# Taking the last token tile of a row-wise product by column halves, with a signal after each half

## The diff under test

In `split_rows`, for all products but ple_gate, the last token tile is computed for columns 0 to 511 first (nine matmuls: three rows of weights by three parts), and then for columns 512 to 1023. The first half ends with a new semaphore, `y_half`, the second with `y_full` as before. The signals `ring_used` of the first two of these three rows of weights are given in the second half. In `out_product` the last matmul of the left half of each tile now signals `y_half` too, and the last weights of the left half are released by `y_half` and not by `ring_used`. ScalarE's square of a tile's left half waits for the left half alone, where there is a signal for it (tile 3 of r = 0, 1, 4, 6; all tiles of r = 3 and 5), and its square of the right half waits for `y_full`. The number of instructions that compute is the same.

```diff
+        def first_half(r, tt):
+            if r in (3, 5):
+                return y_half, {3: 2, 5: 7}[r] + tt + 1
+            if tt == TT - 1:
+                return y_half, {0: 1, 1: 2, 4: 7, 6: 12}[r]
+            return y_full, 4 * r + tt + 1
+
+        HALF_FREE = {"h_out": 6, "d_out": 11}
...
-                    if name in outs and 2 * i + j == ROWS[name] - 1:
+                    if name in HALF_FREE and 2 * i + j == KD // 2 - 1:
+                        unit_free.append((y_half, HALF_FREE[name]))
+                    elif name in outs and 2 * i + j == ROWS[name] - 1:
                         unit_free.append(outs[name])
...
             def y_squares(r, tt):
-                act.wait_ge(*((eg_ready, 2 * (tt + 1)) if r == 2 else (y_full, 4 * r + tt + 1)))
+                act.wait_ge(*((eg_ready, 2 * (tt + 1)) if r == 2 else first_half(r, tt)))
                 if r:
                     act.wait_ge(yr_ready, 4 * r)
                 for h in range(1 if r == 2 else 2):
+                    if h:
+                        act.wait_ge(y_full, 4 * r + tt + 1)
...
-                def products(k, tt, wh, wl):
+                def products(k, tt, wh, wl, halves=range(2)):
...
-                        for h in range(2):
+                        for h in halves:
...
-                tail = []
+                tail = [None] * 3
                 for tt in range(TT):
+                    by_half = tt == TT - 1 and name != "ple_gate"
                     if tt == TT - 1 and turn is not None:
                         turn_tile(turn, 0)
-                    for k in range(nk - 3, nk):
-                        if tt == 0:
-                            x_ready_for(k)
-                            tail.append(unit(name, k))
-                        ins = products(k, tt, *tail[k - nk + 3])
-                        if k == nk - 1:
-                            ins.then_inc(s_last, 1)
-                        elif tt == TT - 1:
-                            ins.then_inc(ring_used, 1)
+                    for halves in ((0,), (1,)) if by_half else (range(2),):
+                        for i, k in enumerate(range(nk - 3, nk)):
+                            if tt == 0:
+                                x_ready_for(k)
+                                tail[i] = unit(name, k)
+                            ins = products(k, tt, *tail[i], halves)
+                            if k == nk - 1:
+                                ins.then_inc(y_half if by_half and halves[0] == 0 else s_last, 1)
+                            elif tt == TT - 1 and halves[-1] == 1:
+                                ins.then_inc(ring_used, 1)
...
                     ins = m.matmul(b[:, :], xl, wh, start=False, stop=(k == KD - 1))
-                if tts[-1] == TT - 1 and j:
+                    if half == 0 and k == KD - 1:
+                        ins.then_inc(y_half, 1)
+                if tts[-1] == TT - 1 and j and u != KD // 2 - 1:
                     ins.then_inc(*((ring_used, 1) if u < KD - 1 else (y_full, 1)))
```

More of the change, by code:

```diff
@@ L465, in program @@
         tp_full, ht_act, ht_vec = sem("tp_full"), sem("ht_act"), sem("ht_vec")
-        y_full, yss_ready, yr_ready = sem("y_full"), sem("yss_ready"), sem("yr_ready")
+        y_full, y_half, yss_ready, yr_ready = sem("y_full"), sem("y_half"), sem("yss_ready"), sem("yr_ready")
         t_full, x_ready, gain_in = sem("t_full"), sem("x_ready"), sem("gain_in")
```

## The computation

```python
def _rmsnorm(x, g):
    y = xf * lax.rsqrt(jnp.mean(xf * xf, axis=-1, keepdims=True) + EPS)
    return (y * g.astype(jnp.float32)).astype(x.dtype)
...
x = x + _rmsnorm(merged @ w_o[i], g_post_mix[i])              # r = 0: w_o
h = _rmsnorm(x, g_pre_ffn[i])
u = _causal_dwconv(h @ w_up[i], w_conv[i], b_conv[i])
a, v = u[..., :D_FF], u[..., D_FF:]
x = x + _rmsnorm((jax.nn.gelu(a) * v) @ w_down[i], g_post_ffn[i])   # r = 1: down
gate = jax.nn.sigmoid((x @ w_ple_gate[i]).astype(jnp.float32))
x = x + _rmsnorm(e * gate, g_ple[i])                          # r = 2: ple_gate
...
h = h + rms_norm(mix, a_norm_post[a])      # r = 3: h_out, r = 5: d_out (mix ends in @ w_out)
ff = squared_relu_mlp(rms_norm(h, mlp_norm_pre[layer]), mlp_w_up[layer], mlp_w_down[layer])
h = h + rms_norm(ff, mlp_norm_post[layer]) # r = 4: down0, r = 6: down1
```

## The kernel as it stood

| | before |
|---|---|
| time, median of 3 runs | 2162.66 us (2158.92 to 2163.47) |
| the profiled execution: its own time / its span | 2161.84 us / 2160.1 us |
| PE busy | 2093.6 us (97%), 10814 matmuls |
| DVE busy | 1056.7 us (49%) |
| ACT busy | 828.9 us (38%) |
| POOL busy | 280.3 us (13%) |
| PE's share of the chain that ended last | 91% |
| mean granted TensorE clock | 0.995 |

### Its profile

One profiled execution on the slowest core, in us unless ns is written; L12 is line 12 of the kernel. 1 busy time (PEld: TensorE's weight loads), 2 busy tenths in 40 slices (PEclk: granted clock), 3 DMA queues, 4 the chain that ended last, 5 costly groups with the idle time before them and its releaser, 6 DMA issues.

```text
span 2160.1 us, 27021 instructions
## 1 busy us (share of the span) xinstructions
PE 2093.6 (97%) x10814; PEld 1721.1 (80%) x10814; DVE 1056.7 (49%) x1762; ACT 828.9 (38%) x1521; POOL 280.3 (13%) x337
## 2 busy tenths in 40 slices
PE   7999999999999999899999999999999999999998
PEld 6977556888887877788887888888877778888887
DVE  4432846565555343666656533433554556334333
ACT  4144845353333233423233422322445554223222
POOL 8300000010000000223323100000343201000000
PEclk9999999999999999999999999999999999999999
DMA  6335511323332222221121223222243212322222
GB/s 157 82 106 95 69 40 59 117 69 98 98 98 98 98 78 98 88 79 59 59 79 59 89 98 98 98 98 98 79 127 98 78 59 89 98 98 98 98 97 78
DMA packets 172346, 192.00 MB, mean 89 GB/s; under 512 B 22866, under 2 KB 141949, under 8 KB 172221
## 3 DMA queue, kind: packets, MB, share of 16 engines
q1 hardware_dynamic: 168301, 176.30, 26.1%
q0 software_dynamic: 3904, 13.97, 3.5%
q10 hardware_dynamic: 16, 0.00, 0.0%
HBM read 182.91 MB, written 7.34 MB: 88 GB/s over the span
## 4 chain that ended last, share of the span: by engine, by line
PE 91%; DVE 4%; ACT 2%; issue 1%; DMA 1%; POOL 1%; SPq 0%; POOLq 0%; ACTq 0%; DVEq 0%
PE bank L2426 25%; PE bank L2296 12%; PE bank L2298 12%; PE bank L2297 12%; PE bank L2836 2%; PE bank L2363 2%; PE bank L2364 2%; PE bank L2365 2%; PE bank L2871 1%; PE bank L2873 1%; PE bank L2872 1%; PE bank L2892 1%; PE bank L2894 1%; PE bank L2565 1%; PE bank L2893 1%; PE bank L2551 1%
## 5 line engine op out<-in xcount | busy, mean ns | idle before, releaser
L1553 DVE TENSOR_TENSOR WHL<-raw,WHL 128x1024 fp32r<-128x1024 f32 x310 | 392.2, 1266 | 501.1 <-ACT WHL L939 500.8
L939 ACT ACTIVATE WHL<-raw 128x1024 fp32r<-128x1024 f32 x310 | 326.3, 1054 | 542.7 <-PE bank L2426 346.2
L2296 PE MATMUL bank<-HXh,WHL 128*128 128x512 f32 x1152 | 455.0, 395 | 2.7 <-DVE BIG L1769 1.6
L2298 PE MATMUL bank<-HXh,WHL 128*128 128x512 f32 x1152 | 450.4, 391 | 0.0
L2297 PE MATMUL bank<-HXl,WHL 128*128 128x512 f32 x960 | 373.6, 389 | 0.0
L2426 PE MATMUL bank<-WHL,HXh 128*128 128x512 f32 x1376 | 370.5, 391 | 1.3 <-DVE HXl L1538 1.3
L2426 PEld LDWEIGHTS bank<-WHL,HXh 128*128 128x128 f32 x1376 | 258.6, 188 | 56.9 <-issue 1.9
L2296 PEld LDWEIGHTS bank<-HXh,WHL 128*128 128x128 f32 x1152 | 217.4, 189 | 51.2 <-issue 7.0
L2298 PEld LDWEIGHTS bank<-HXh,WHL 128*128 128x128 f32 x1152 | 217.2, 189 | 46.3
L2426 PE MATMUL bank<-WHL,HXl 128*128 128x512 f32 x688 | 212.3, 390 | 0.0
L2297 PEld LDWEIGHTS bank<-HXl,WHL 128*128 128x128 f32 x960 | 180.4, 188 | 36.3
(11 more groups left out here) (318 smaller groups left out, 3237.7 us busy)
## 6 DMA issues: line engine op xcount, KB each, us to landing
raw<-in_mlp_w_up_dram SPq DMA_DIRECT2D x64, 512.0 KB, 4.6
raw<-in_mlp_w_down_dram SPq DMA_DIRECT2D x64, 512.0 KB, 4.3
raw<-in_w_up_dram SPq DMA_DIRECT2D x44, 512.0 KB, 5.2
raw<-in_a_w_in_dram SPq DMA_DIRECT2D x32, 512.0 KB, 4.6
raw<-in_w_in_dram SPq DMA_DIRECT2D x24, 512.0 KB, 4.8
raw<-in_w_down_dram SPq DMA_DIRECT2D x22, 512.0 KB, 4.3
raw<-in_w_kv_dram SPq DMA_DIRECT2D x16, 512.0 KB, 4.2
rel_dram<-GB POOLq DMA_DIRECT2D x1, 5120.0 KB, 53.9
```

The source lines that it names most:

```text
L939: return a.activation(dst, src, ACT.Copy, **k)
L1553: v.tensor_tensor(dst(1), src, dst(0).bitcast(F32), ALU.subtract).then_inc(w_lo, 1)
L2296: m.matmul(b[:, :], w[0][:, k, :], x[0][:, k, :], start=(k == 0), stop=False)
L2298: return m.matmul(b[:, :], w[1][:, k, :], x[0][:, k, :], start=False, stop=(k == KD - 1))
```

## On the chip

The edit hardly moved the run time (-0.13%).

| | before | changed |
|---|---|---|
| time, median of 21 runs each | 2162.66 us (2157.83 to 2165.01) | 2158.69 us (2156.59 to 2162.65) |
| ratio of the times | | 0.9987, 95% interval 0.9981 to 0.9992 |
| the profiled execution: its own time / its span | 2161.84 / 2160.1 us | 2158.21 / 2156.5 us |
| PE busy | 2093.6 us | 2093.5 us, 10814 matmuls |
| ACT busy | 828.9 us | 828.3 us |

The change makes the kernel 0.13% faster, 2.8 us by the ratio, with 1.7 to 4.1 us as the interval. No engine has less work; TensorE waits less.

The account below looks back on a forecast made before the run. TensorE, busy for 97% of the span, was taken as the bound, so only its waits or the kernel's end could gain. 2.9 us gained less 0.6 us lost gave 2.3 us net: 2160.3 us, range 2157.3 to 2163.2 us.

Parts of the forecast that it names:

- 0.72 us gained behind down and 0.72 us at the end of the kernel: After down and the last product nothing covers the chain; the left square done early shortens it 0.72 us each, 1.4 us.
- 0.72 us gained at h_out and at d_out, with 0.6 us of TensorE's wait of 1.33 us left: Before tile 0's transposes at h_out and d_out: one square less in the chain, 0.72 us twice, 1.4 us.
- no gain behind w_o and down0: Behind w_o and down0: tile 3's squares stand behind the transposes' copies on ScalarE, so an earlier signal is no use.
- 0.6 us lost behind w_o, since two weight buffers are released later: Behind w_o: buffers released after 12 and 15 of 18 matmuls, not 6 and 12; copies TensorE awaits start 0.6 us later.
- elsewhere ScalarE comes to these weights later than their release, so nothing is lost: Outside w_o: ScalarE reaches the weight splits after their release, so no loss was counted there.
- way to 2166 us: Later release reaches TensorE behind w_o, down, down0 (4.2 us), VectorE's norms slip; gains eaten, about 3 us lost; slower 0.06.
- The sum: Whole kernel: 2.9 us gained, 0.6 us lost, 2.3 us net, 0.11%; chance of same 0.76, faster 0.18.

## Looking back

### Why the prediction of 2.3 us, within 0.2%, held

The main cause: the square of a tile's left half, 0.72 us on ScalarE, used to stand in the open at four places (behind down, at the end of the kernel behind down1, and behind tile 1 of h_out and of d_out), because ScalarE waited for the whole tile; now it is done while TensorE works on the right half. The kernel took 0.9987 of the time before (0.9981 to 0.9992). TensorE's waits, in the traces of eight kernels (us); the first three columns are the waits before the transposes of the next stage, the last is the wait before the first product behind w_o, where the change has its price:

| kernel | behind down | at h_out | at d_out | behind w_o |
|---|---|---|---|---|
| before | 2.23 | 1.33 | 1.33 | 0.52 |
| changed | 1.50 | 0.60 | 0.59 | 0.88 |
| only the early squares of h_out and d_out | 2.28 | 0.60 | 0.60 | 0.52 |
| only the last tiles by halves | 1.50 | 1.38 | 1.38 | 0.88 |
| order of the matmuls alone, squares late | 2.28 | 1.38 | 1.37 | 0.89 |
| halves in down, down1, h_out and d_out, not in w_o and down0 | 1.50 | 0.60 | 0.59 | 0.52 |
| before, left square twice | 2.85 | 1.95 | 1.94 | 0.52 |
| changed, left square twice | 1.67 | 0.60 | 0.60 | 0.89 |

Each part of the change moves its own waits; the others stay to 0.05 us, the price of a semaphore wait that the second square now has everywhere (1.38 and not 1.33 us, 2.28 and not 2.23 us). With the new order of the matmuls but the left squares only behind the whole tile, the kernel took 1.0006 of the time before (0.9996 to 1.0016), against 0.9987 (0.9981 to 0.9992) with the early squares. Doubling the left square lengthens the waits at h_out and d_out by 0.6 us in the old kernel and not at all in the new one.

**Forecast: 0.72 us gained behind down and 0.72 us at the end of the kernel.** Right. The transposes behind down came 0.74 us closer, the end of the span 0.72 us closer. At both places nothing else is left for TensorE to do, so a shorter chain shows in full.

**Forecast: 0.72 us gained at h_out and at d_out, with 0.6 us of TensorE's wait of 1.33 us left.** Right: 0.73 and 0.74 us shorter, 0.60 and 0.59 us left. The chain that ends there started with tile 1's two squares; now it starts with the right one, since the left one is done before the tile is complete.

**Forecast: no gain behind w_o and down0.** Right. ScalarE takes tile 3's squares there only after the copies of the transposes (in the changed kernel at 444.00 us, behind copies that start at 441.15 us). With these two products whole again the kernel took 0.9980 of the time before (0.9971 to 0.9989), no worse than the change as a whole.

**Forecast: 0.6 us lost behind w_o, since two weight buffers are released later.** Right in kind, but this term of the sum was too large: it measured 0.37 us. The first weight copy did start six matmuls later, as forecast: 3.94 us after tile 0's transposes and not 2.58 us. The copies of the transposes then followed with no gap, which was forecast too. What was mis-sized is the time of the two weight copies: the forecast laid them end to end at 1.06 us each, 2.12 us, but in the trace an instruction starts before the record of the one ahead of it ends, and from the start of the first weight copy to the start of the copies of the transposes it was 1.91 us (439.24 to 441.15). So these started 5.85 us after tile 0's transposes, 5.46 us before the change, 0.39 us later.

**Forecast: elsewhere ScalarE comes to these weights later than their release, so nothing is lost.** Right: behind down0 the wait for weights is 0.25 us and was 0.19 us, and it is 0.24 us in the kernel that takes down0 whole, so the later release is not the cause. Behind down the weight copies follow the squares at once, as before. The prediction's way to 2166 us had the release, 1.4 us later, reach TensorE in full at three places: 0.37 us reached it behind w_o, and nothing behind down and down0.

**Not in the forecast: the second square's own semaphore wait.** It costs about 0.05 us behind w_o and behind down0, where nothing is gained.

**The sum.** 2.9 us gained and 0.6 us lost were forecast; the events at the changed places give 2.92 less 0.37, 2.55 us, and the ratio 2.8 us (1.7 to 4.1). The median of 2158.69 us is 1.6 us below the forecast of 2160.3 us and inside its range.

**What stays open: a share of the clock.** The mean granted clock was 0.993 in 21 of 50 runs of the kernel before and in 3 of 11 runs with the order alone, but in none of 55 runs of the four kernels with early squares (the changed one and its parts). At the other end, 0.997 was seen in 10 of the 50 and in 2 of the 55. The means of the 50 and of the 55 are 0.9945 and 0.9951. The 0.0006 between them are worth about 1 us, an estimate from the times at 0.993 and 0.997 below (6.4 us for 0.004). So shorter waits may also bring the lower clock less often; the runs show neither that nor the contrary, and the 2.55 us, read from waits, does not depend on it.

**What the spans of two single traces would have said.** 3.6 us, a full microsecond too much. +0.51 us had arisen ahead of the tiles taken by halves (0.05 us of it from the second semaphore wait), and -1.59 us came from TensorE's clock at the start of ple_gate (0.83 in a stretch of 10 us before, 1.00 after). Two kernels that kept the long wait there, 2.28 us, also ran this stretch at 1.00, so the long wait alone does not bring the fall. The waits' totals mislead in the same way. Here TensorE's longest group of waits, before and changed, with its total, its times and the longest one in us:

```profile
PE bank L2347 <- DVE BIG L1514: 10.1, 6, 4.1
```

```profile
PE bank L2360 <- DVE BIG L1527: 7.2, 6, 2.6
```

Half of the 2.9 us between them is real (0.73 and 0.74 us at h_out and d_out). Nearly all of the rest is one wait in the border behind ple_gate, 4.09 us before and 2.60 us changed, where TensorE came later because it had just run at the lower clock; the transposes behind the wait (894.90 us before, 893.76 us changed) and the first product of that border ahead of them (886.80 and 885.66 us) are both 1.14 us earlier, so nothing was gained between the two. A wait that shrinks because the waiter is late is no gain.

### What to carry to other kernels

Where an engine consumes a result in pieces, give it a signal per piece and let the producer finish the pieces one after the other: the gain per place is what the consumer does to the first piece, and only where nobody else covers the chain. Before splitting everywhere, read for each place whether the consumer gets to the piece early at all, and which buffers the new order holds longer; here two of six places (w_o and down0) gained nothing, and one of them cost 0.37 us. A further semaphore wait between two short instructions cost about 0.05 us each time. For effects of a tenth of a per cent compare single events and their waits in the two traces, place by place, since the span also carries drift and clock that the change did not make.

### What the runs showed of the hardware

The times of this kernel scatter by up to 9 us, and they go with TensorE's granted clock. In one comparison of 29 runs of the kernel before (2156.75 to 2165.66 us), the 17 with a mean granted clock of 0.993 or 0.994 took 2164 us on average, the 12 with 0.996 or 0.997 took 2158 us; the 11 with 0.993 took 2164.2 us and the 7 with 0.997 took 2157.8 us. Many of the low stretches lie behind waits of TensorE, but not behind the same ones in each trace: at the start of ple_gate in the trace before and not in the changed one, in a stretch of the border behind ple_gate (884 to 892 us) at 0.79 changed and at 1.00 before. A wait is not needed either. In the kernel before, the clock fell behind 64 small matmuls (64x32) with no idle time on either side of them, and the matmuls of 128x512 that followed were 0.43 us apart and not 0.23 us:

```profile
134.40 3.76 PE L2521 MATMUL bank<-kcmp,BIG 64*128 64x32 f32 x64
138.09 0.60 PE L2296 MATMUL bank<-HXh,WHL 128*128 128x512 f32 x1
138.49 0.63 PE L2297 MATMUL bank<-HX2l,WHL 128*128 128x512 f32 x1
138.91 0.63 PE L2298 MATMUL bank<-HXh,WHL 128*128 128x512 f32 x1
```

The Trainium skill, "TensorE: Matmul & The Clock Gate", section "What's actually happening", says that this gate on TensorE's clock passes it at one of two levels, that it goes by how busy TensorE has been lately, and that its measuring is not tied to the kernel's start, so that the same kernel can meet it differently from run to run; the scatter agrees with that. With the left square doubled, where the waits before tile 0's transposes rose to between 1.93 and 2.00 us, the clock fell there in four of six cases; behind w_o, h_out, down0 and d_out in the six kernels with one left square, where these waits were 0.59 to 1.38 us, it fell in none. That is a count, not a rule.

ScalarE read one PSUM bank while TensorE wrote the next at no cost to either that the traces show: the early squares took 0.60 us as the late ones did, and the matmuls beside them kept their pace of about 0.23 us. The Trainium skill, "PSUM — Partial Sum Buffer", section "Summary: rules for kernel authors", asks for exactly this, a different bank for the reader and for the running matmuls.

In the chain that is left at h_out GpSimd meets VectorE. The same GpSimd instruction took 1.31 us beside VectorE's addition to `X`, and 0.32 us a moment later without it (timeline of the changed kernel):

```profile
1189.88 1.28 DVE L1615 SCALAR_TENSOR_TENSOR X<-PB,small,X 128x1024 f32<-128x1024 f32 x1 [0.37 <-POOL small L755]
1189.93 1.31 POOL L696 TENSOR_SCALAR small<-small 128x1 f32<-128x1 f32 x1
...
1192.44 0.32 POOL L696 TENSOR_SCALAR small<-small 128x1 f32<-128x1 f32 x1 [0.55 <-ACT BIG L1015]
```

The Trainium skill, "SBUF — State Buffer", section "Summary: rules for kernel authors", states that when VectorE has two SBUF inputs and the GpSimd instruction reads SBUF, the one that is issued second waits until the first is done. The 1.31 us agree: GpSimd's instruction starts 0.05 us after VectorE's and ends within 0.1 us of it (1191.24 and 1191.16 us). By that the collision costs about 1 us, an estimate (1.31 less 0.32), more than the 0.60 us of TensorE's wait that is left there. To take it away wasn't tried here.
